# A causal depthwise convolution on TensorE: from one diagonal matrix per tap to Toeplitz blocks of 64 channels by 2 time phases

## The edit

The channels of a tile are taken as two blocks of 64. For each block, ScalarE copies the even and odd tokens of `u` into two halves of the partitions (64 channels by 2 phases). A convolution over 23 taps is then 12 matmuls ("delays") of a 128 x 128 matrix with 128 columns, whose result holds both phases of the output. GpSimd multiplies a constant fold pattern by columns of weights that come by DMA to write the 12 matrices of a block, into a ring of 5 blocks. VectorE does the other 8 taps, and adds the result in four pieces, each of 64 partitions by 128 elements. The units of `conv_in` are no longer shared with GpSimd. The mean is summed by a matrix of 1/1024, which gives it on all partitions at once. Some buffers move to make room.

```diff
-CONV_PE_LAST = 20
-CONV_PE, CONV_POOL = 12, 4
+CONV_DELAYS = 12
+CONV_PE = 2 * CONV_DELAYS - 1
+CONV_BLOCKS = D // HALF
+CONV_RING = 5
...
-POOL_SHARE = ("w_in", "wkv_x", "conv_in")
+POOL_SHARE = ("w_in", "wkv_x")
...
# TensorE
             def convolve(k):
-                bank, ring = banks[5 + k % 3], diag_ring[k % 2]
-                n_pe = pe_taps(k)
-                pe.wait_ge(S["conv_u"], k + 2 - k % 2)
+                bank = banks[5 + k % 3]
+                pe.wait_ge(S["conv_phases"], k + 1)
                 if k >= 3:
-                    pe.wait_ge(S["conv_out_of"], k - 2)
-                for i in range(n_pe):
-                    pe.wait_ge(S["conv_diag"], TAPS_BEFORE[k] + i + 1)
-                    m = mm(bank[:, 0:T], ring[:, i * P:(i + 1) * P], u[:, k, i:i + T], i == 0, i == n_pe - 1)
-                m.then_inc(S["conv_pe"], 1)
+                    pe.wait_ge(S["conv_done"], k - 2)
+                for half in range(2):
+                    b = 2 * k + half
+                    toep, out = toep_ring[b % CONV_RING], bank[:, half * P:(half + 1) * P]
+                    pe.wait_ge(S["conv_toep"], b + 1)
+                    for d in range(CONV_DELAYS):
+                        m = mm(out, toep[:, d * P:(d + 1) * P], phases[:, b, d:d + P], d == 0, d == CONV_DELAYS - 1)
+                    m.then_inc(S["conv_pe"], 1)
+
+            def conv_mean(k):
+                pe.wait_ge(S["conv_done"], k + 1)
+                m = mm(banks[4][:, 0:T], const("ones_d"), convt[:, k, :], k == 0, k == KT - 1)
+                if k == KT - 1:
+                    m.then_inc(S["conv_mean"], 1)
...
                 for n in range(8):
                     pair("conv_in", n, unit + n, h, h_ready(4) if n == 0 else None,
                          twice_sums if n == 0 else None, twice_rows if n == 0 else None)
-                    if n >= 5 and n % 2 == 1:
-                        conv_sums((n - 5) // 2)
+                    if n >= 3:
+                        conv_mean(n - 3)
                     if n >= 2:
                         convolve(n - 2)
                 convolve(6)
-                conv_sums(2)
+                conv_mean(5)
                 convolve(7)
-                conv_sums(3)
-                pe.wait_ge(S["conv_mean_diag"], 2)
-                spread(banks[3], 0).then_inc(S["conv_mean"], 1)
+                conv_mean(6)
+                conv_mean(7)
...
# VectorE
-                for tap in range(pe_taps(k) + CONV_POOL, CONV_TAPS):
+                for tap in range(CONV_PE, CONV_TAPS):
...
-                last_step()
-                dve.wait_ge(S["conv_pe"], k + 1)
-                dve.tensor_tensor(acc, acc, banks[5 + k % 3][:, 0:T], ALU.add).then_inc(S["conv_out_of"], 1)
-                dve.wait_ge(S["conv_out_of"], k + 1)
-                dve.wait_ge(S["conv_pool"], k + 1)
-                dve.tensor_tensor(acc, acc, pool_acc[k % 2], ALU.add).then_inc(S["conv_done"], 1)
+
+            def conv_add(k):
+                last_step()
+                dve.wait_ge(S["conv_pe"], 2 * k + 2)
+                for half in range(2):
+                    rows = slice(half * HALF, (half + 1) * HALF)
+                    for phase in range(2):
+                        src = banks[5 + k % 3][phase * HALF:(phase + 1) * HALF, half * P:(half + 1) * P]
+                        dst = convt[rows, k, phase:T:2]
+                        m = dve.tensor_tensor(dst, src, dst, ALU.add)
+                m.then_inc(S["conv_done"], 1)
...
                     conv_in(n)
+                    low(unit + n + 3)
                     if n >= 2:
                         conv_taps(n - 2)
-                    low(unit + n + 3)
+                        conv_add(n - 2)
...
# GpSimd
-            def conv_taps(k):
...
+            def conv_toeplitz(b):
+                if b == 0:
+                    kept(pool, "down0", 3)
+                    pool.wait_ge(S["toep_in"], 16)
+                if b >= CONV_RING:
+                    pool.wait_ge(S["conv_pe"], b - CONV_RING + 1)
+                n = 2 * CONV_DELAYS
+                shape = [P, n, HALF]
+                pool.tensor_tensor(toep_ring[b % CONV_RING][:, :].rearrange("p (d c) -> p d c", d=n),
+                                   const("fold").unsqueeze(1).broadcast_to(shape),
+                                   toep_cols[:, b * n:(b + 1) * n].unsqueeze(2).broadcast_to(shape), ALU.mult).then_inc(S["conv_toep"], 1)
...
# ScalarE
-            def conv_diagonals(k):
...
+            def conv_phases(k):
+                for half in range(2):
+                    rows = slice(half * HALF, (half + 1) * HALF)
+                    act.wait_ge(S["conv_u"], k + 1)
+                    for phase in range(2):
+                        m = act.activation(phases[phase * HALF:(phase + 1) * HALF, 2 * k + half, U_PAD // 2:],
+                                           u[rows, k, U_PAD + phase:U_PAD + T:2], ACT.Copy)
+                m.then_inc(S["conv_phases"], 1)
...
-                conv_diagonals(0)
+                act.dma_start(toep_cols[:, :], dram["conv_toep"]).then_inc(S["toep_in"], 16)
...
-                    if n >= 2:
-                        conv_diagonals(n - 1)
-                conv_diagonals(7)
+                    if n % 2 == 1:
+                        conv_phases(n - 1)
+                        conv_phases(n)
+                load_sqrt()
                 for p in range(KT // 2):
-                    act.wait_ge(S["conv_centred"], 2 * p + 2)
+                    act.wait_ge(S["conv_centred"], p + 1)
                     act.activation(tiles(squares)[:, two(p), :], convt[:, two(p), :], ACT.Square).then_inc(S["conv_squared"], 1)
-                load_sqrt()
```

More of the change, by code:

```diff
@@ L64 @@
     ("norm_final_g", KT), ("norm_mix_2", 2 * KT), ("norm_ffn_2", 2 * KT), ("conv_b_in", 2 * KT),
-    ("conv_w_dw", CONV_TAPS * KT), ("conv_b_dw", KT), ("ln_g", KT), ("ln_b", KT),
+    ("conv_w_dw", (CONV_TAPS - CONV_PE) * KT), ("conv_b_dw", KT), ("ln_g", KT), ("ln_b", KT),
     ("q_gain", 1), ("k_gain", 3), ("cmp_b1", 2), ("cmp_pos", 2 * CMP_BLOCK), ("b_i", 1), ("b_f", 1),
@@ L76 @@
 C32 = [("ident", P), ("ones", P), ("half_cols", 2), ("rotate", P), ("pick", ML_HEADS * P),
-       ("cmp_seen", NT * CMP_W), ("inv_freq", 1), ("head_rows", NSA_R)]
+       ("cmp_seen", NT * CMP_W), ("inv_freq", 1), ("head_rows", NSA_R), ("ones_d", P), ("fold", HALF)]
 C16 = [("ident16", P), ("distance", 2 * P), ("slopes", ATT_HEADS * P), ("causal", P),
@@ L206 @@
 SIGNALS = """
-vecs_in consts_in positions_in mem_in x0_in x1_in x2_in x3_in slot0_in slot1_in slot2_in slot3_in w1_in stored
+vecs_in consts_in positions_in mem_in x0_in x1_in x2_in x3_in slot0_in slot1_in slot2_in slot3_in w1_in w2_in toep_in stored
 weights_hi weights_lo weights_lo_pool half_done lin_done lin_read_dve lin_read_act
@@ L218 @@
 twice_gain twice_squared twice_summed twice_inverse twice_root twice_diag twice_spread twice_rows
-conv_gate conv_u conv_diag conv_pe conv_pool conv_out_of conv_done conv_sums conv_mean_diag conv_mean
+conv_gate conv_u conv_phases conv_toep conv_pe conv_done conv_mean
 conv_centred conv_squared conv_squares_summed conv_inverse conv_root conv_root_diag conv_root_spread
@@ L257, in build @@
         c16 = sb("c16", C16_N, BF16)
-        w2 = sb("w2", 2 * P)
         small = sb("small", SMALL)
@@ L321, in build @@
         gate_rows = sb("gate_rows", 7 * T, F32, mix_scope)
-        gm2 = sb("gm2", 2 * T, F32, mix_scope)
+        gm_end = sb("gm_end", T, F32, mix_scope)
         G = slice(0, ML_HEADS)
@@ L365, in build @@
         conv_act = Operand("conv_act", KT, conf_scope)
-        diag_ring = [sb(f"conv_diag{i}", CONV_PE_LAST * P, F32, conf_scope) for i in range(2)]
-        pool_tap = sb("conv_pool_tap", T, F32, conf_scope)[:, :]
-        pool_acc = [sb(f"conv_pool{i}", T, F32, conf_scope)[:, :] for i in range(2)]
+        phases = sb("conv_phases", CONV_BLOCKS * (T + U_PAD) // 2, F32, conf_scope)[:, :].rearrange("p (b t) -> p b t", b=CONV_BLOCKS)
+        toep_cols = sb("conv_toep_cols", CONV_BLOCKS * 2 * CONV_DELAYS, F32, conf_scope)
+        toep_ring = [sb(f"conv_toep{i}", CONV_DELAYS * P, F32, conf_scope) for i in range(CONV_RING)]
         conf_scope.close()
-        def pe_taps(k):
-            return CONV_PE if k < KT - 2 else CONV_PE_LAST
-        TAPS_BEFORE = [sum(pe_taps(j) for j in range(k)) for k in range(KT + 1)]
         nsa_scope = ExitStack()
@@ L385, in build @@
         hid, kcmp = nsa_buf("hid", 2 * 16), nsa_buf("kcmp", 2 * 2 * CMP_W)
-        w1 = nsa_buf("w1", CMP_BLOCK * P)
+        w1, w2 = nsa_buf("w1", CMP_BLOCK * P), nsa_buf("w2", 2 * P)
         n_p = [w1[:, i * BANK:(i + 1) * BANK] for i in range(3)]
@@ L462, in sync_program @@
             sp.dma_start(c16[:, :], dram["c16"]).then_inc(S["consts_in"], 16)
-            sp.dma_start(w2[:, :], dram["cmp_w2"]).then_inc(S["consts_in"], 16)
             load(2)
@@ L636, in mlstm_scores @@
                     pe.wait_ge(S["ml_exp"], 2 * hd)
```

(52 more changed lines are left out.)

## The computation

```python
def conformer_conv_module(h, w_in, b_in, w_dw, b_dw, ln_g, ln_b, w_out):
    a, g = jnp.split(h @ w_in + b_in, 2, axis=-1)
    u = a * jax.nn.sigmoid(g)
    u = lax.conv_general_dilated(
        u, w_dw[:, None, :].astype(u.dtype), window_strides=(1,),
        padding=[(CONV_WIDTH - 1, 0)], dimension_numbers=('NWC', 'WIO', 'NWC'),
        feature_group_count=D_MODEL) + b_dw
    uf = u.astype(jnp.float32)
    mu = jnp.mean(uf, axis=-1, keepdims=True)
    var = jnp.mean(jnp.square(uf - mu), axis=-1, keepdims=True)
    uf = (uf - mu) * lax.rsqrt(var + LN_EPS) * ln_g.astype(jnp.float32) + ln_b.astype(jnp.float32)
    u = jax.nn.silu(uf).astype(h.dtype)
    return u @ w_out
```

## The kernel as it stood

| | before |
|---|---|
| time, median of 2 runs | 1207.43 us (1204.61 to 1210.26) |
| time of the profiled execution | 1219.57 us |
| its span | 1217.8 us |
| PE busy | 1150.6 us (94%) |
| PEld busy | 1104.0 us (91%) |
| DVE busy | 793.4 us (65%) |
| ACT busy | 569.9 us (47%) |
| POOL busy | 156.5 us (13%) |
| mean granted TensorE clock | 0.962 |

### Its profile

One profiled execution on the slowest core, in us unless ns is written; L12 is line 12 of the kernel. 1 busy time (PEld: TensorE's weight loads), 2 busy tenths in 40 slices (PEclk: granted clock), 3 DMA queues, 4 the chain that ended last, 5 costly groups with the idle time before them and its releaser, 6 DMA issues.

```text
span 1217.8 us, 21157 instructions
## 1 busy us (share of the span) xinstructions
PE 1150.6 (94%) x8998; PEld 1104.0 (91%) x8998; DVE 793.4 (65%) x1245; ACT 569.9 (47%) x994; POOL 156.5 (13%) x109
## 2 busy tenths in 40 slices
PE   6997999989999998997799999999999998999998
PEld 5986889879999998996699999999998778999998
DVE  4497555747888654899656666564757757666543
ACT  4455345445444446445254444453326646444332
POOL 3321321001000003585210000011000001000000
PEclk9899999999999999998799999998989999999999
DMA  9321335414565465311024554564422003455352
GB/s 357 111 104 69 139 126 183 172 41 145 202 208 174 149 204 201 105 70 70 35 104 173 188 194 143 190 243 187 147 102 104 2 1 139 173 186 185 127 186 80
DMA packets 27311, 174.10 MB, mean 143 GB/s; under 512 B 3024, under 2 KB 3536, under 8 KB 11088
## 3 DMA queue, kind: packets, MB, share of 16 engines
q1 hardware_dynamic: 26928, 168.55, 39.3%
q10 hardware_dynamic: 288, 4.19, 0.9%
HBM read 171.68 MB, written 1.05 MB: 142 GB/s over the span
## 4 chain that ended last, share of the span: by engine, by line
PE 75%; DVE 17%; ACT 5%; issue 1%; DMA 1%; SPq 1%; POOL 0%; ACTq 0%; DVEq 0%; POOLq 0%
PE bank L480 74%; DVE conv L1425 5%; DVE low_ring L1078 4%; ACT high_ring L1884 2%; DMA raw_ring<-in_w_in 1%; PE bank L886 1%; ACT h_hi L1903 1%; DVE nsa_small L1595 1%; DVE mqk L1172 1%; ACT L1899 1%; DVE norm_diag L1103 1%; DVE x L1122 0%; DVE h_lo L1098 0%; DVE nsa_w L1621 0%; ACT nsa_w L2157 0%
## 5 line engine op out<-in xcount | busy, mean ns | idle before, releaser
L1884 ACT ACTIVATE high_ring<-raw_ring 128x1024 fp32r<-128x1024 f32 (+2 forms) x346 | 318.6, 969 | 415.2 <-PE bank L480 411.0
L480 PE MATMUL bank<-h_hi,high_ring 128*128 128x256 f32 (+1 forms) x1584 | 452.4, 286 | 18.5 <-POOL low_ring L1806 9.5
L480 PE MATMUL bank<-h_lo,high_ring 128*128 128x256 f32 (+1 forms) x1584 | 448.0, 283 | 0.0
L480 PE MATMUL bank<-h_hi,low_ring 128*128 128x256 f32 (+1 forms) x1584 | 447.5, 283 | 0.0
L1078 DVE TENSOR_TENSOR low_ring<-raw_ring,high_ring 128x1024 fp32r<-128x1024 f32 (+3 forms) x319 | 354.6, 1150 | 126.0 <-ACT high_ring L1884 125.9
L480 PEld LDWEIGHTS bank<-h_hi,high_ring 128*128 128x128 f32 (+1 forms) x1584 | 304.7, 192 | 20.8 <-issue 16.8
L480 PEld LDWEIGHTS bank<-h_hi,low_ring 128*128 128x128 f32 (+1 forms) x1584 | 306.0, 193 | 0.3
L480 PEld LDWEIGHTS bank<-h_lo,high_ring 128*128 128x128 f32 (+1 forms) x1584 | 304.7, 192 | 0.5 <-issue 0.2
L480 PE MATMUL bank<-hidden_hi,high_ring 128*128 128x256 f32 x528 | 146.6, 278 | 0.0
L480 PE MATMUL bank<-hidden_lo,high_ring 128*128 128x256 f32 x528 | 146.6, 278 | 0.0
L480 PE MATMUL bank<-hidden_hi,low_ring 128*128 128x256 f32 x528 | 146.6, 278 | 0.0
(11 more groups left out here) (297 smaller groups left out, 1642.3 us busy)
## 6 DMA issues: line engine op xcount, KB each, us to landing
raw_ring<-in_ffn_in SPq DMA_DIRECT2D x44, 1024.0 KB, 4.8
raw_ring<-in_w_up SPq DMA_DIRECT2D x22, 1024.0 KB, 4.9
raw_ring<-in_ffn_out SPq DMA_DIRECT2D x32, 704.0 KB, 4.1
raw_ring<-in_w_in SPq DMA_DIRECT2D x11, 1024.0 KB, 8.1
raw_ring<-in_w_down SPq DMA_DIRECT2D x16, 704.0 KB, 4.1
raw_ring<-in_nsa_in SPq DMA_DIRECT2D x10, 1024.0 KB, 4.9
raw_ring<-in_wkv_x SPq DMA_DIRECT2D x8, 1024.0 KB, 4.9
raw_ring<-in_conv_in SPq DMA_DIRECT2D x8, 1024.0 KB, 5.0
```

Of the source, the lines that this page charges most:

```text
L480: return pe.matmul(out, lhs, rhs, start=start, stop=stop, skip_group_check=True)
L1884: act.activation(hi[:, ks, :], raw[:, ks, :], ACT.Copy).then_inc(S["weights_hi"], 1)
```

## On the chip

Slower: a run takes 2.0% more time than it did.

The changed kernel takes 1234.72 us (median of 11 runs, 1231.29 to 1240.27) against 1211.09 us for the kernel before (10 runs, 1204.5 to 1221.2): 23.6 us more, ratio 1.0196 (95% interval 1.0163 to 1.0229). The profiled execution took 1236.01 us, its span 1234.2 us, mean granted clock 0.965. The profiled execution of the kernel before, 1219.57 us, lies 8.5 us above the median of its runs, so the two profiles are only 16.4 us apart.

The account below looks back on a forecast made before the run. VectorE bounded the stage before, TensorE would after: 483 + 41 (projection units) + 52 (convolution) + 4 (mean) + 1.5 us (last additions) puts centring near 582 instead of 594.2 us, about 12 us gained: 1195 us, between 1183 and 1204.

Parts of the forecast that it names:

- The step that failed: Conformer convolution stage: VectorE, which bounds it, loses some 20 us of work, so the gate on TensorE becomes the longer one.
- put at 483 us in the forecast: Start of the predicted TensorE sum: from 483 us come projection units, convolution, mean and last additions, until centring near 582 us.
- 12 us were forecast: Stage up to the layer norm: centring begins near 582 us instead of 594.2 us, a gain of about 12 us.
- The forecast of 52 us for the 384 short records: Convolution on TensorE: 192 matmuls of 128 columns, 384 records at 0.128 us, about 52 us with some waits.
- The rival that ended near the measured time: Convolution: weight loading sets the pace, 384 x 0.242 = 93 us, kernel about 1236 us; slower by over 2% got 0.05.

## Afterwards

### Why the prediction was wrong

The forecast was 1195 us (1183 to 1204), 12 us less than before; measured were 1234.7 us, 23.6 us more. Two things that the sum did not hold account for it, each about as large as the whole loss: GpSimd held VectorE up (the kernel without this took 25.7 us less), and buffers that moved slowed matmuls everywhere (20.1 us, measured in the kernel before). The change does bring a gain of about 20 us, but that makes up for only one of the two.

**First cause: GpSimd's block building holds VectorE.** The step that failed said that the change leaves VectorE some 20 us less work, so that TensorE becomes the gate, and it counted GpSimd only as something TensorE might wait for. Measured over the Conformer, VectorE's busy time rose by 10.9 us, from 112.2 to 123.1 us. While GpSimd writes a Toeplitz block (16 of them, 3.05 us each), a VectorE instruction such as a tap stands until the block is done: 2.92 us instead of 0.50 us. The mean tap rose from 635 to 831 ns, and five blocks in a row delayed the norm ahead of the second projection unit: TensorE's work from there on, put at 483 us in the forecast, started at 495.0 us instead of the 485.1 us of before. With the blocks brought by DMA and GpSimd idle, a tap took 485 ns, VectorE was busy for 85.0 us, and the kernel took 1209.05 us, 25.7 us less than as changed.

The Trainium skill's page "SBUF — State Buffer", section "SBUF: two separate sides", says that VectorE and GpSimd share a pair of ports under an exclusive lock: whichever starts first has it for the whole instruction, and the other waits. By the same section of the Trainium skill this concerns, of VectorE's instructions, those that run in a two-port mode, and those that read two SBUF tensors while GpSimd's instruction reads SBUF. The trace agrees: 2.92 us for a tap with two such inputs beside a block built from two SBUF tables, 0.16 us for a multiplication whose other input is a PSUM bank. The sign was there before: a tap of 2.63 us stood in the chain of waits, at the same moment as a subtraction on GpSimd. Chain of waits and GpSimd's timeline of the kernel before:

```profile
522.37 2.63 DVE conv L1425
```

```profile
522.36 2.35 POOL L1806 TENSOR_TENSOR low_ring<-raw_ring,high_ring 128x1024 fp32r<-128x1024 f32 x1 [0.31 <-ACT high_ring L1884]
```

The kernel before paid the same price in smaller coins. GpSimd was busy for longer there, 73.6 us of the Conformer against 48.4 us, but most of its instructions were about 1 us long: its mean tap of 635 ns lies 150 ns over the free one, 14 us over 96 taps.

**Second cause: the buffers moved, and matmuls all over the kernel slowed.** The sum took it for granted, without a reason, that outside the Conformer nothing changes. The resized tables moved the streamed activations from 64 to 96 bytes past a multiple of 128. The kernel before, with 32 unused bytes that move them in the same way and no other edit, took 1230.94 us, 20.1 us more than without. Its matmuls in the feed-forward blocks then start 118.4 ns apart, as in the changed kernel; unmoved, they start 113.3 ns apart in some blocks and 117.8 ns in others.

The kernel before so moved and the changed kernel, with the activations at the same distance past a multiple of 128, are 1234.7 - 1230.9 = 3.8 us apart. So the 23.6 us are about 20 us from the placement and about 4 us from the rest of the change. Those 4 us lie in the Conformer (5.7 us between the two profiled executions), where the held VectorE turned a gain of 20 us into a small loss.

**What held.** TensorE does become the gate once VectorE is free. With the blocks by DMA the Conformer, up to its output projection, shrank from 145.7 to 125.5 us, by 20.2 us where 12 us were forecast, even at the poorer matmul pace. The forecast of 52 us for the 384 short records was close: 47.3 us as changed, 44.0 us with DMA. VectorE's four-piece addition was also no trouble, at 289 ns a piece. The rival that ended near the measured time (1236 us, a short record as dear as a long one at 0.242 us) came near by luck: the records cost 0.12 us.

**What stays open.** With the activations back at 64 bytes past a multiple of 128, the changed kernel took 1228.7 us and the one with DMA 1202.3 us, 6.0 and 6.7 us less, not 20: the profiled executions of both mostly stayed at 117.8 ns. What decides between 113.3 and 117.8 ns was not found. One rival is untested: the activations were then back at the same remainder by 128 bytes but not by 256, for they started at 131008 = 511 x 256 + 192, and in the kernel before at 131904 = 515 x 256 + 64. The start alone cannot be all of it, since the kernel before shows both paces in feed-forward blocks whose operands start at the same address.

### What to carry to other kernels

Price work on GpSimd by what VectorE does in the meantime: look in the trace for VectorE instructions that are long just while one of GpSimd runs, and for each that may be caught count the length of GpSimd's instruction, not its own. And when an edit resizes a buffer, compare the spacing of untouched matmuls in the two traces before looking for reasons in the edited code; a dummy buffer in the kernel before, which moves its operands to the offset that they have in the changed kernel, tells how much of a difference is placement.

### What the runs showed of the hardware

The spacing of back-to-back matmuls of 256 columns, 128 x 128 weights, at a granted clock of 1.00, went by where the streamed operand starts within 128 bytes, the weights starting at a multiple of 128 (time between two of VectorE's adds to `x`, which come 132 matmuls apart, over 132; second feed-forward block):

| start past a multiple of 128 bytes | kernels | us | ns per matmul |
|---|---|---|---|
| 64 | before | 14.96 | 113.3 |
| 64 | changed, and changed with blocks by DMA, both moved by 96 bytes (and before, third feed-forward block) | 15.54 to 15.55 | 117.8 |
| 96 | changed; before moved by 32 bytes; changed with blocks by DMA | 15.62 to 15.63 | 118.3 to 118.4 |
| 0 | changed, and changed with blocks by DMA, both moved by 32 bytes | 15.84 | 120.0 |

At 64 there are two paces, which change within one execution; at 0 and 96 the feed-forward blocks showed one each. The remainder by 128 is not the whole rule: in the kernel before, the Conformer's output projection has its operand at 0 and showed 119 ns. Why the start matters no run here shows.
